# The rests of split rows and projection tiles: from GpSimd to fixed places on VectorE

## What was changed

GpSimd's subtractions go; VectorE does them at written places between its other work (`split_rows`, `split_tiles`). VectorE scales two rows at a time and puts the rest of the pair before between them. ScalarE rounds tiles by a table (`ROUND_AFTER`) that says after which unit which tiles come. In layer 1 the first five tiles are rounded and subtracted ahead of the rows: two at the end of the dense mixer, three in the norm. TensorE's wait for all the scaled rows ahead of unit 0 goes.

```diff
--- before.py
+++ after.py
@@ -78,6 +78,9 @@
 SPLIT_UNIT = [next(u for u, unit in enumerate(UNITS) if n in unit) for n in SPLIT]
 NSP = len(SPLIT)
 HIGHS = 5
+EARLY = 2
+ROUND_AFTER = {0: (5, 6), 1: (7, 8), 2: (9, 10), 3: (11,), 4: (12,), 6: (13, 14, 15), 8: (16, 17), 10: (18, 19),
+               11: (20, 21)}
 OUT_ORDER = (2, 3, 4, 5, 6, 7, 0, 1)
 OUT_K = (3, 3, 2)
 OUT_BANKS = (0, 1, 6, 7)
@@ -403,15 +406,6 @@
             pool.dma_start(tmpA[:, 0, :].bitcast(I32), pos.partition_broadcast(P)).then_inc(S("pos_loaded"), 16)
             pool.wait_ge(S("par_loaded"), 80)
             for l in range(2):
-                for i in range(4):
-                    pool.wait_ge(S("u_rounded"), 4 * l + i + 1)
-                    nc.gpsimd.tensor_tensor(*(x[:, 2 * i:2 * i + 2, :].rearrange("p k t -> p (k t)")
-                                              for x in (u_low, uT, u_high)), ALU.subtract).then_inc(S("u_split"), 1)
-                for n in range(NSP):
-                    pool.wait_ge(S("tile_rounded"), l * NSP + n + 1)
-                    nc.gpsimd.tensor_tensor(split_tile(l, SPLIT[n], ring_low), split_tile(l, SPLIT[n], ring),
-                                            tile_high[:, n % HIGHS, :, :], ALU.subtract)\
-                        .then_inc(S("tile_split"), 1)
                 for lev in range(1, 6):
                     for g in range(2):
                         if lev == 1:
@@ -441,8 +435,6 @@
                 b = pb[u % 2]
                 if u >= 2:
                     pe.wait_ge(S("proj_taken"), i - 1)
-                if u == 0:
-                    pe.wait_ge(S("u_ready"), KB * (l + 1))
                 if unit[0] in ("av", "gv"):
                     c = CHUNK_OF[unit[0]]
                     loaded(pe, LAYER0[l] + c)
@@ -1092,24 +1084,29 @@
             def norm_std(n):
                 if 0 < n < 4:
                     squares(n)
+                if n == 2:
+                    for i in range(EARLY, HIGHS):
+                        round_tile(1, i)
                 act.wait_ge(S("norm_summed"), n + 1)
                 link(a(std[:, :], norm_bank(n)[:, 0:T], ACT.Ln, scale=1.0 / D, bias=epsr[:, 0:1]))
                 a(rstd[:, :], std[:, :], ACT.Exp, scale=-0.5).then_inc(S("std_ready"), 1)
 
-            def round_tiles(l, u):
-
-                for n in range(NSP):
-                    if SPLIT_UNIT[n] != u:
-                        continue
-                    loaded(act, LAYER0[l] + CHUNK_OF[SPLIT[n]])
-                    if n >= HIGHS:
-                        act.wait_ge(S("proj_done"), l * NU + SPLIT_UNIT[n - HIGHS] + 1)
-                    a(tile_high[:, n % HIGHS, :, :], split_tile(l, SPLIT[n], ring), ACT.Copy)\
-                        .then_inc(S("tile_rounded"), 1)
+            def round_tile(l, n):
+
+                loaded(act, LAYER0[l] + CHUNK_OF[SPLIT[n]])
+                if n >= HIGHS:
+                    act.wait_ge(S("proj_done"), l * NU + SPLIT_UNIT[n - HIGHS] + 1)
+                elif l:
+                    act.wait_ge(S("gate_up_done"), FT)
+                    if n == HIGHS - 1:
+                        act.wait_ge(S("act_ready"), FT)
+                a(tile_high[:, n % HIGHS, :, :], split_tile(l, SPLIT[n], ring), ACT.Copy)\
+                    .then_inc(S("tile_rounded"), 1)
 
             def take(l, u):
                 take_bank(l, u)
-                round_tiles(l, u + 2)
+                for n in ROUND_AFTER.get(u, ()):
+                    round_tile(l, n)
 
             def take_bank(l, u):
 
@@ -1152,8 +1149,9 @@
                     act.wait_ge(S("u_ready"), KB * l + 2 * i + 2)
                     a(*(x[:, 2 * i:2 * i + 2, :].rearrange("p k t -> p (k t)") for x in (u_high, uT)), ACT.Copy)\
                         .then_inc(S("u_rounded"), 1)
-                for u in range(2):
-                    round_tiles(l, u)
+                if l == 0:
+                    for n in range(HIGHS):
+                        round_tile(l, n)
                 for u in range(4):
                     take(l, u)
                 act.wait_ge(S("wag_mixed"), l + 1)
@@ -1342,6 +1340,8 @@
                             dense_round(c + 2)
                         if c + 1 < FT:
                             dense_round_down(c + 1)
+                    for n in range(EARLY):
+                        round_tile(1, n)
                     use_ln_exp()
             def round_weights(c):
 
@@ -1471,10 +1471,33 @@
                 link(tt(r, r, k, ALU.add))
                 ts(r, r, 3.1415925, -3.1415925, ALU.min, ALU.max).then_inc(S("angles_ready"), 1)
 
+            def split_tiles(l, *tiles):
+
+                for n in tiles:
+                    dve.wait_ge(S("tile_rounded"), l * NSP + n + 1)
+                    tt(split_tile(l, SPLIT[n], ring_low), split_tile(l, SPLIT[n], ring),
+                       tile_high[:, n % HIGHS, :, :], ALU.subtract).then_inc(S("tile_split"), 1)
+
+            def split_rows(l, i):
+
+                dve.wait_ge(S("u_rounded"), 4 * l + i + 1)
+                tt(*(x[:, 2 * i:2 * i + 2, :].rearrange("p k t -> p (k t)") for x in (u_low, uT, u_high)),
+                   ALU.subtract).then_inc(S("u_split"), 1)
+
             for l in range(2):
                 link(v.memset(ypad[:, :, 0:1], 0.0))
-                scale_rows(2 * l, "mix_g", l, "u_ready")
+                if l:
+                    split_tiles(l, *range(EARLY, HIGHS))
+                dve.wait_ge(S("std_ready"), 2 * l + 1)
+                for i in range(4):
+                    for k in (2 * i, 2 * i + 1):
+                        stt(uT[:, k, :], hT[:, k, :], PR(l, "mix_g", k), rstd[:, :], ALU.mult, ALU.mult)\
+                            .then_inc(S("u_ready"), 1)
+                    if i:
+                        split_rows(l, i - 1)
+                split_rows(l, 3)
                 if l == 0:
+                    split_tiles(l, *range(HIGHS))
                     dve.wait_ge(S("pos_loaded"), 16)
                     dve.wait_ge(S("par_loaded"), 80)
                 ts(negb[:, :], prm[:, l, PCOL["gb"]:PCOL["gb"] + GP], -1.0, None, ALU.mult)\
@@ -1482,6 +1505,7 @@
                 if l == 0:
                     rotary_angles()
 
+                split_tiles(l, 5, 6, 7, 8, 9, 10, 11)
                 dve.wait_ge(S("proj_taken"), l * NU + 4)
                 link(tt(ym[:, 6, :], ypad[:, 6, 0:T], ypad[:, 6, 1:T + 1], ALU.subtract))
                 stt(ym[:, 6, :], ym[:, 6, :], PR(l, "mu", 6), ypad[:, 6, 1:T + 1], ALU.mult, ALU.add)\
@@ -1507,8 +1531,10 @@
                     link(tt(x, x, cosT[:, :].unsqueeze(1).to_broadcast(two), ALU.mult))
                     tell(tt(x, x, rtmp, ALU.add), "qk_ready", 3 * l + i + 1)
 
+                split_tiles(l, 12)
                 rotate(0)
                 rotate(1)
+                split_tiles(l, 13, 14, 15)
 
                 dve.wait_ge(S("sw_ready"), l + 1)
                 link(v.tensor_tensor_scan(flat(tmpC), C("reset", 512), flat(sw), 0.0, ALU.mult, ALU.add))
@@ -1539,6 +1565,7 @@
                 for p in range(RP):
                     last = stt(bonus[:, p, :], r_[:, p, :], PR(l, "rk", p), tmpB[:, p, :], ALU.mult, ALU.mult)
                 last.then_inc(S("rk_ready"), 1)
+                split_tiles(l, 16, 17)
 
                 dve.wait_ge(S("decay_ready"), l + 1)
                 link(tt(flat(aa), flat(aa), flat(kk), ALU.mult))
@@ -1572,8 +1599,10 @@
                         last = ts(x, x, rden[:, b, t:t + 1], None, ALU.mult)
                     last.then_inc(S("prob_ready"), 1)
 
+                split_tiles(l, 18, 19)
                 soft_max(0)
                 soft_max(1)
+                split_tiles(l, 20, 21)
                 dve.wait_ge(S("rksum_done"), l + 1)
                 tt(bonus[:, :, :], bank[3][:, :].rearrange("p (a t) -> p a t", a=RP), v_, ALU.mult)\
                     .then_inc(S("bonus_ready"), 1)
@@ -1775,6 +1804,7 @@
                             dense_rest(c + 2)
                         if c + 1 < FT:
                             dense_rest_down(c + 1)
+                    split_tiles(1, *range(EARLY))
                     add_residual("down_done", FT)
 
             dve.wait_ge(S("logits_done"), 1)
```

## The computation

```python
for layer in range(DEPTH):                      # DEPTH = 2
    u = rms_norm(h, mix_norm_g[layer])          # (1, 256, 1024)
    proj = u @ w_in[layer]                      # 1024 -> 3600 columns
    ...                                         # RWKV-7, dilated attention and GLA on slices of proj
    h = h + mixed @ w_out[layer]
    u = rms_norm(h, ffn_norm_g[layer])
    if layer % 2 == 0:
        h = h + swiglu(u, ffn_w_gate[i], ffn_w_up[i], ffn_w_down[i])
    else:
        h = h + moe_swiglu(u, moe_router[i], moe_w_gate[i], moe_w_up[i], moe_w_down[i])
```

## Where the time went without the edit

| | |
|---|---|
| time, median of 3 runs (lowest to highest) | 1799.9 us (1797.37 to 1800.8) |
| the profiled execution: its own time, its span | 1799.62 us, 1797.7 us |
| mean granted TensorE clock | 0.969 |
| TensorE matmul busy | 1689.5 us (94%) |
| VectorE busy | 1257.7 us (70%) |
| ScalarE busy | 998.9 us (56%) |
| GpSimd busy | 167.8 us (9%), of it 113.7 us in the 44 rests of tiles |
| projections, layer 0 and layer 1 | from 27 us and from 488 us on |
| share of TensorE in the chain that ended last | 90% |

### Profiler output for the unedited kernel

The page is one execution under the profiler, slowest core; times in us unless marked ns, Lnnn a source line. Parts: engine busy times, 40 slices in busy tenths (PEclk is TensorE's granted clock), DMA queues, the critical chain, the costliest instruction groups (busy, mean ns, idle before and its releaser), DMA issues.

```text
span 1797.7 us, 29492 instructions
## 1 busy us (share of the span) xinstructions
PE 1689.5 (94%) x11902; PEld 1516.3 (84%) x11902; DVE 1257.7 (70%) x1758; ACT 998.9 (56%) x1561; POOL 167.8 (9%) x137
## 2 busy tenths in 40 slices
PE   5987998999789899899999999999999999999997
PEld 5766878999686688699989899989899899898996
DVE  6723536555355263498888888988888888888895
ACT  3533214333334312276777776777767777767774
POOL 5443100000353240000000000000000000000000
PEclk8997999999899789899999999999999999999999
DMA  5330022554333100479998998999989999999991
GB/s 224 141 129 36 1 87 94 187 190 180 141 119 141 59 1 36 176 268 346 357 347 334 362 342 337 359 346 334 366 335 341 358 342 351 352 330 355 352 363 67
DMA packets 40670, 430.80 MB, mean 240 GB/s; under 512 B 4912, under 2 KB 5040, under 8 KB 5728
## 3 DMA queue, kind: packets, MB, share of 16 engines
q1 hardware_dynamic: 40496, 428.89, 63.6%
q0 software_dynamic: 48, 0.13, 0.1%
HBM read 427.95 MB, written 1.05 MB: 239 GB/s over the span
## 4 chain that ended last, share of the span: by engine, by line
PE 90%; DVE 4%; ACT 2%; POOL 2%; issue 1%; DMA 0%; DVEq 0%; SPq 0%; ACTq 0%
PE bank L908 35%; PE bank L922 17%; PE bank L822 7%; PE bank L465 6%; PE bank L833 4%; PE bank L754 3%; PE bank L452 3%; PE bank L934 2%; PE bank L959 2%; POOL ring_low L412 2%; PE bank L435 1%; PE bank L548 1%; DVE uT L1444 1%; PE bank L979 1%; PE bank L562 1%
## 5 line engine op out<-in xcount | busy, mean ns | idle before, releaser
L908 PE MATMUL bank<-w_high,x_even 128*96 128x256 f32 x1792 | 334.9, 281 | 1.2 <-DVE x_even L1828 1.2
L908 PE MATMUL bank<-w_high,x_odd 128*96 128x256 f32 x1792 | 333.8, 280 | 0.0
L1822 DVE TENSOR_TENSOR ring_low<-ring,w_high 128x1024 fp32r<-128x1024 f32 x256 | 301.4, 1218 | 36.3 <-ACT w_high L1352 35.4
L908 PEld LDWEIGHTS bank<-w_high,x_even 128*96 128x96 f32 x1792 | 255.0, 162 | 9.4 <-DVE x_even L1828 1.3
L908 PEld LDWEIGHTS bank<-w_high,x_odd 128*96 128x96 f32 x1792 | 254.8, 161 | 8.1
L1352 ACT ACTIVATE w_high<-ring 128x1024 fp32r<-128x1024 f32 x256 | 256.3, 1054 | 0.0
L1822 DVE TENSOR_TENSOR lent_low<-lent,w_high 128x1024 fp32r<-128x1024 f32 x192 | 225.6, 1215 | 4.9 <-ACT w_high L1352 4.9
L1352 ACT ACTIVATE w_high<-lent 128x1024 fp32r<-128x1024 f32 x192 | 192.4, 1056 | 0.0
L922 PE MATMUL bank<-down_odd_high,hcol 128*96 128x512 f32 x448 | 164.2, 407 | 1.2 <-DVE hcol L1862 1.2
L922 PE MATMUL bank<-down_even_high,hcol 128*96 128x512 f32 x448 | 164.1, 407 | 0.0
L1408 ACT ACTIVATE hcol<-bank 128x96 fp32r<-128x96 f32 x224 | 55.7, 249 | 193.8 <-PE bank L979 193.8
(11 more groups left out here) (313 smaller groups left out, 3466.6 us busy)
## 6 DMA issues: line engine op xcount, KB each, us to landing
ring<-in_moe SPq DMA_DIRECT2D x128, 1536.0 KB, 8.5
lent<-in_moe SPq DMA_DIRECT2D x96, 1536.0 KB, 8.5
ring<-in_ffn SPq DMA_DIRECT2D x22, 1536.0 KB, 6.5
ring<-in_w_in SPq DMA_DIRECT2D x18, 1536.0 KB, 6.2
ring<-in_w_out SPq DMA_DIRECT2D x4, 1536.0 KB, 6.2
ring<-in_w_out SPq DMA_DIRECT2D x2, 1024.0 KB, 4.7
cst<-in_const SPq DMA_DIRECT2D x1, 1360.5 KB, 9.3
ring<-in_w_in SPq DMA_DIRECT2D x2, 576.0 KB, 3.6
```

The lines of the kernel that those rows point to most:

```text
L908: last = mm(bank[4 + par][0:CAP, 0:2 * P], x_high[:, x, at:at + CAP], w[y], start=(q + k + x + y == 0), stop=(q == 1 and k == 3 and x == 1))
L1822: tt(half(low_slot(c % MRING), q), half(slot(c % MRING), q), w_high[:, c % 2, q, :], ALU.subtract).then_inc(S("low_ready"), 1)
```

## Expected

TensorE was taken to set the whole kernel's time, waiting for the split where the change acts. Gains of 7 (layer 1 start), 3.5 (layer 0 start) and 3 (roundings), less 1.6 (three tiles), make 12: 1788 us, range 1780 to 1795.

## On the chip

Faster: a run takes 0.76% less time than it did.

| | before | after |
|---|---|---|
| time, median (lowest to highest) | 1800.12 us (1797.37 to 1800.8), 4 runs | 1786.13 us (1785.57 to 1786.59), 4 runs |
| ratio to before | 1 | 0.9924, 95% interval 0.9909 to 0.994 |
| span of the profiled execution | 1797.7 us | 1784.2 us |
| GpSimd busy | 167.8 us | 43.1 us |
| VectorE busy | 1257.7 us | 1256.8 us |

The kernel after is faster by 14.0 us, 0.8%. VectorE took over 44 rests of tiles and 8 of rows and is busy no longer than before: its own other steps got shorter by as much.

A forecast was written before the change was run, and what follows sets the result against it.

The forecast's parts named there:

- 3 us for the roundings: Ahead of the next softmax, both layers: ScalarE's tile roundings leave the chain by moving before the heads; half counted, 3 us.
- The start of layer 1: Residual scaling to first projection matmul: tiles ready beforehand, first matmuls need only two rows; stream gains about 7 us.
- The start of layer 0: First projection matmuls of layer 0: first tile's rest still comes behind the rows, so gain about 3.5 us.
- Three rests ahead of the decay scan: VectorE, before decay scan and third rotation: three tiles now stand on the chain, charged 0.8 us a layer.
- The end of the contention with GpSimd: VectorE, whole kernel: most of 59 us of added rests fits into what the vanished GpSimd contention frees.

## Afterwards

### Why the prediction came out right, and where its terms did not

The forecast was 1788 us and 1786.13 us was measured. That the two are so close is partly luck: two terms of the sum were off by a factor of four, in opposite directions (10.3 us too little gain for the heads, 5.2 us too little loss for three tiles), and what the prediction had no term for took another 3.3 us. Every number of spans and chains below is of one profiled execution each; the times in us of whole kernels are medians, and a difference of 1 us between them says nothing.

- Main cause of the outcome. The gain of 14.0 us comes for the most part from three roundings of ScalarE per layer that no longer stand between the attention heads. Moved alone, in a kernel that kept all rests on GpSimd, they took the time from 1799.48 to 1789.30 us, 10.2 of the 14.0 us. Earlier starts of the two projections gained as much again in the chain, and all of it was lost at other points. The prediction counted 3 us for the roundings, by halving the roundings' own time (1.99 and 1.05 us in each of two layers). In the chains the two head stages became 7.65 and 5.63 us shorter, 13.3. In layer 0 all 3.04 us of the roundings counted, and TensorE's clock more than doubled them: behind the first two roundings 16 matmuls took 7.75 us instead of 5.37, with a mean granted clock of 0.73 instead of 1.00 from 115 to 125 us, and behind the third 48 took 7.40 instead of 5.87. The step that was mis-sized is this: half of the roundings' own time was counted, and nothing for the slower clock behind them.
- The start of layer 1, forecast about 7 us: right in size. From the residual to the first projection matmul it was 16.89 us and is 10.02. It is made of a gain of 8.4 us behind the start of the scaling (10.70 to 2.33 us up to the first matmul) and a loss of 1.5 us ahead of it, which the prediction did not have: three rests of early tiles hold up the scaling. With the first five tiles of layer 1 rounded and subtracted behind the rows instead it is 13.57 us and the kernel takes 1789.55.
- The start of layer 0, forecast 3.5 us: right. From the standard deviation to the first matmul it was 11.14 us (16.04 to 27.18) and is 7.61 (15.58 to 23.19).
- Three rests ahead of the decay scan, charged with 0.8 us a layer: mis-sized. They cost 3.4 us a layer (15.63 to 19.04 us between first rotation and key norm). The prediction saw that they stand on the chain, but had no row for a charge below their own 3.50 us. VectorE did wait 4.40 us ahead of the second rotation, but the rests stand behind it, where the next step is due at once, so nothing hides them. With the same three tiles moved later on ScalarE and VectorE the stretch is 15.62 us and the kernel takes 1778.26. With VectorE's rests alone moved it takes 1785.76, no gain, since ScalarE's three roundings (2.94 us) hold the decay's sigmoid in the same stretch.
- The end of the contention with GpSimd, which makes VectorE's steps longer while it runs, was named as what would make room for 59 us of new work: right. VectorE's busy time is 1256.8 us after 1257.7 with 44 tiles and 8 rests of rows more. And the engine of the rests decides whether the new schedule as a whole pays: with it and the rests on GpSimd the kernel took 1802.62 us, 16.5 more than with them on VectorE and 3.6 more than before. The eight scalings of layer 1 then took 10.11 us instead of 6.29. Behind the first rotation of each layer two rotation steps and the decay scan took 8.8 us together instead of 2.6, as three tiles are now rounded, and subtracted by GpSimd, just then. The three roundings ahead of the heads, moved alone, pay on GpSimd too.
- Not in the prediction. The stretch from first matmul to first rotation became 1.9 and 1.7 us shorter, as TensorE no longer waits for GpSimd's rests there. On the other side 1.7 and 1.9 us were lost ahead of the heads, mostly in slower matmuls (layer 0: two took 2.04 us instead of 1.10 and thirty-two 10.88 instead of 10.32; layer 1: four 2.07 instead of 1.12 and sixteen 6.03 instead of 5.25); 0.9 us between the layers; and 3.0 us from layer 1's inverse to the end. Most of that last piece goes with the clock once more, though no work was moved there: at the start of layer 1's RWKV scan (sixteen matmuls 6.34 us instead of 5.08, mean granted clock 0.66 instead of 0.83 over 10 us) the lead fell from 16.5 to 15.3 us, and by the first expert's matmul, behind the routing (0.50 instead of 0.67), to 13.9. The 1034 us of the experts and the end (58% of the span) took 0.4 us longer. Why the clock came up later there is open. It is no fixed cost of the change: with only the three roundings moved the same sixteen matmuls took 3.65 us, and the piece from layer 1's inverse to the end was 1.8 us shorter than before.

The terms as measured are 6.9 and 3.5 us gained at the two starts, 13.3 in the heads and 3.6 up to the first rotations; lost are 6.8 behind the first rotations, 3.5 ahead of the heads, 0.9 between the layers and 3.0 at the end. With 0.5 for a first load that landed earlier that makes 13.6 us, against 13.5 between the spans.

Open: what the contention alone costs, with GpSimd busy on data that nobody needs beside the kernel after, was not run. The 16.5 us hold GpSimd's longer rests, VectorE's stretched steps and some of the clock; only behind the rotations does the chain part them, as no rest of GpSimd lies in it there.

### What to carry to other kernels

Work on a side engine that stands between TensorE's matmuls and the next step of a short dependent loop can cost its own time and then the clock behind it (here 3.04 us of roundings and 3.9 us of slower matmuls); look for it in the chain of waits, and move it to where TensorE has a long stretch of matmuls to go. Before moving work to VectorE at a set place, ask which step is due next there: a place behind a step that TensorE just released is on the chain, whatever the idle time ahead of that step. And where two engines share one job (round, then subtract), moving one half alone may show nothing, since the other half holds the same point.

### What the runs showed of the hardware

Not every step of VectorE stretched beside GpSimd's 128x1024 rests. A 128x512 tensor_tensor with both inputs in SBUF took 2.71 to 2.84 us instead of 0.69, and a 128x512 scan with both inputs in SBUF 3.24 instead of 1.22. In the kernel before with the three roundings ahead of the heads, where GpSimd ran from 96.49 to 108.29 us, a tensor_tensor with one input in PSUM took 0.68 us at 104.46, and two row maxima over 128x128 in SBUF took 0.61 at 102.82, as they do without GpSimd. The two 128x128 tensor_scalar steps from SBUF to SBUF took 3.19 us instead of 0.56, and ended 0.15 us after GpSimd did.

A placement error on VectorE cost more than one on GpSimd: three late roundings in the heads, with the rests behind them in VectorE's order, made the heads of layer 0 53.2 us, where the same roundings with GpSimd's rests made them 48.4. With the roundings ahead of the heads they took 40.7 us with the rests on either engine.
